# Squares of the gated state-space tiles: from ScalarE to GpSimd

## What was changed

GpSimd multiplies each gated tile with itself and writes `xconv`; ScalarE's square is removed. The products stand ahead of all other work in GpSimd's program. VectorE's low part waits for the product as well as for the high part.

```diff
                 def u_done(t):
 
                     a.wait_ge(*when(("u", l, t)))
-                    scalar.activation(xconv[:, t, :], mixed[:, t, :], ACT.Square).then_inc(*a.step(("usq", l, t)))
                     a.wait_ge(*when(("retv", l, RET_HEADS - 1)))
                     scalar.activation(mixed_high(t), mixed[:, t, :], ACT.Copy, scale=col(g1, "ssd_norm_g")[:, t:t + 1]).then_inc(*a.step(("h_high", "wo1", l, t)))
...
             for l in range(DEPTH):
+                for t in range(KT):
+                    p.wait_ge(*when(("u", l, t)))
+                    gpsimd.tensor_tensor(xconv[:, t, :], mixed[:, t, :], mixed[:, t, :], ALU.mult).then_inc(*p.step(("usq", l, t)))
+            for l in range(DEPTH):
                 back_lows(l)
...
                 def ssd_low(t):
 
                     v.wait_ge(*when(("h_high", "wo1", l, t)))
+                    v.wait_ge(*when(("usq", l, t)))
                     vector.scalar_tensor_tensor(out=mixed_low[:, t, :], in0=mixed[:, t, :], scalar=col(g1, "ssd_norm_g")[:, t:t + 1], in1=mixed_high(t).bitcast(F32), op0=ALU.mult, op1=ALU.subtract).then_inc(*v.step(("h_low", "wo1", l, t)))
```

## What the kernel has to compute

```python
def _layer(x, c, positions, norm_g, w_ada, ...):
    ...
    y = _ssd(xs, dt, A, Bm, Cm) + d_skip[:, None] * xs
    ssd = _rmsnorm(y.reshape(b, L, SSD_WIDTH).astype(x.dtype) * jax.nn.silu(z), ssd_norm_g)
    ...
    mixed = jnp.concatenate([ret.astype(x.dtype), ssd.astype(x.dtype), fox.astype(x.dtype)], axis=-1)
    out = mixed @ w_out
    return x + gate[:, None, :] * out

def _rmsnorm(t, gain=None):
    t32 = t.astype(jnp.float32)
    t32 = t32 * lax.rsqrt(jnp.mean(t32 * t32, axis=-1, keepdims=True) + EPS)
    ...
```

## Baseline

| what | before |
|---|---|
| time, median of 3 runs | 2216.54 us (2213.05 to 2217.16) |
| profiled execution | 2213.85 us, span 2212.0 us |
| TensorE matmul (PE) busy | 2159.3 us, 98% |
| VectorE (DVE) busy | 1674.6 us, 76% |
| ScalarE (ACT) busy | 979.6 us, 44% |
| GpSimd (POOL) busy | 109.6 us, 5% |
| squares of line 1691 | 16, median 407 ns, from 180.9 to 482.8 us |

### One profiled run, no edit

How to read it: one execution, slowest core, us unless ns; L and a number is a source line. 1 busy time by engine, 2 the same in 40 slices (tenths; PEclk the granted TensorE clock), 3 DMA queues, 4 the chain that set the end, 5 groups by cost and what they waited for, 6 DMA issues and landing times.

```text
span 2212.0 us, 33808 instructions
## 1 busy us (share of the span) xinstructions
PE 2159.3 (98%) x14082; PEld 1872.2 (85%) x14082; DVE 1674.6 (76%) x3056; ACT 979.6 (44%) x1574; POOL 109.6 (5%) x86
## 2 busy tenths in 40 slices
PE   5999999989999999999999999999999999999999
PEld 4988889978878877778888888867989889999999
DVE  5978889888668686547874899976368767677994
ACT  3448535684433354353222433321344446644552
POOL 0000000000000122210000000000000222100000
PEclk9999999999999999999999999999999999999999
DMA  9864378534331111125552355535542212664553
GB/s 343 276 222 152 115 252 257 163 131 158 92 96 58 58 58 39 39 73 185 180 191 96 124 197 196 197 118 186 162 116 77 77 58 77 181 217 155 191 181 124
DMA packets 280809, 324.53 MB, mean 147 GB/s; under 512 B 28496, under 2 KB 261456, under 8 KB 280528
## 3 DMA queue, kind: packets, MB, share of 16 engines
q1 hardware_dynamic: 280656, 322.36, 45.3%
HBM read 321.29 MB, written 1.05 MB: 146 GB/s over the span
## 4 chain that ended last, share of the span: by engine, by line
PE 87%; DVE 8%; ACT 3%; DMA 1%; issue 1%; POOL 0%; SPq 0%; ACTq 0%; DVEq 0%
PE ps L779 85%; DVE parts L2161 2%; DVE ring L2114 1%; DMA ring<-w_ada_t 1%; ACT w_high L1576 1%; PE ps L1305 1%; ACT hT L1761 0%; DVE arena L2297 0%; DMA c_rows<-c_row 0%; DVE arena L2303 0%; POOL parts L2060 0%; DVE parts L2568 0%; ACT arena L1686 0%; DVE arena L2600 0%; DVE arena L2298 0%
## 5 line engine op out<-in xcount | busy, mean ns | idle before, releaser
L779 PE MATMUL ps<-parts,w_high 128*128 128x256 f32 (+2 forms) x6632 | 1136.4, 321 | 9.6 <-ACT w_high L1576 6.5
L779 PEld LDWEIGHTS ps<-parts,w_high 128*128 128x128 f32 (+1 forms) x6632 | 967.0, 189 | 121.4 <-issue 20.5
L779 PE MATMUL ps<-parts,parts 128*128 128x256 f32 (+1 forms) x3508 | 609.5, 315 | 6.2 <-DVE parts L2386 2.4
L779 PEld LDWEIGHTS ps<-parts,parts 128*128 128x128 f32 x3508 | 509.7, 189 | 56.1 <-DVE parts L2386 3.3
L1576 ACT ACTIVATE w_high<-ring 128x1024 fp32r<-128x1024 f32 (+2 forms) x442 | 439.2, 1011 | 260.6 <-PE ps L779 145.4
L2568 DVE TENSOR_TENSOR parts<-ring,w_high 128x1024 fp32r<-128x1024 f32 (+2 forms) x282 | 323.7, 1154 | 118.1 <-ACT w_high L1576 117.8
L2114 DVE CUSTOM_DVE_ANT_0 ring<-ring,c_rows,cols 128x1024 f32<-128x1024 f32 x144 | 183.0, 1280 | 23.9 <-DMA ring<-ada_w_t 9.1
L2060 POOL TENSOR_TENSOR parts<-ring,w_high 128x512 fp32r<-128x512 f32 x80 | 109.2, 1391 | 1777.9 <-ACT w_high L1576 1777.9
L779 PE MATMUL ps<-arena 128*64 128x256 f32 (+7 forms) x928 | 180.5, 393 | 1.0 <-DVE arena L2765 0.5
L2600 DVE SCALAR_TENSOR_TENSOR arena<-arena,cols 128x512 f32<-128x512 f32 (+1 forms) x240 | 159.5, 664 | 6.2
L779 PEld LDWEIGHTS ps<-arena 128*128 128x128 f32 (+2 forms) x928 | 121.3, 169 | 46.2 <-issue 19.1
(11 more groups left out here) (272 smaller groups left out, 1796.1 us busy)
## 6 DMA issues: line engine op xcount, KB each, us to landing
ring<-w_in SPq DMA_DIRECT2D x118, 1024.0 KB, 5.4
ring<-ada_w_t SPq DMA_DIRECT2D x48, 1024.0 KB, 4.9
ring<-ffn_w_up SPq DMA_DIRECT2D x44, 1024.0 KB, 5.1
ring<-w_ada_t SPq DMA_DIRECT2D x24, 1024.0 KB, 7.7
ring<-w_out SPq DMA_DIRECT2D x16, 1024.0 KB, 5.0
ring<-ffn_w_down SPq DMA_DIRECT2D x16, 1024.0 KB, 5.1
ring<-w_out SPq DMA_DIRECT2D x16, 512.0 KB, 5.1
ring<-w_mlstm_out SPq DMA_DIRECT2D x8, 1024.0 KB, 5.0
```

The source lines that it names most:

```text
L779: return tensor.matmul(o, a, b, start=first, stop=last)
```

## A guess before measuring

The prediction took the state-space loop between VectorE and ScalarE as the bound; 12 delays of 0.46 us, 5.6 us in all, with nothing for the removed squares, gave 2222 us, range 2217 to 2227 us.

## Timing with the edit

New time over old: 1.0020, so close to no change.

With the change the kernel takes 2224.04 us (median of 20 runs, 2213.04 to 2227.14); before it took 2218.02 us (20 runs, 2212.32 to 2222.36). The ratio is 1.0020, with a 95% interval of 1.0011 to 1.0028, so the kernel is slower by 4.4 us (0.0020 x 2218), with 2.4 to 6.2 us in the interval; the two medians lie 6.0 us apart, near its upper end. Single runs of one kernel differ by 10 to 14 us, so two profiled executions can't be subtracted as a whole; the loop of the state-space stage, which repeats to 0.01 us, can.

What follows compares the result with a forecast made beforehand.

Steps and rivals of the forecast that it cites:

- the square on ScalarE: State-space stage: ScalarE already waits 0.78 us for VectorE, so taking away 16 squares mostly lengthens that wait and gains nothing.
- the loop sets the end for about six of eight tiles in a layer: State-space stage, both layers: the VectorE-ScalarE loop sets the end for about six tiles; TensorE stays behind it for the others.
- The case that the forecast named against itself: State-space stage: VectorE operations beside the squares are not held, or TensorE's queued work absorbs most loss; time 2217.5 us.
- later stages give nothing back: After the state-space stage: TensorE is busy almost throughout, so later stages have no room to give the delay back.
- The loss per tile: State-space loop: a GpSimd product of about 0.70 us costs VectorE two thirds of that, about 0.46 us.
- the low part's new wait costs nothing: State-space stage: VectorE's new wait for the square, three tiles later, costs nothing.

## Afterwards

### Why the prediction was nearly right, and where it was off

**What made the kernel slower.** In the state-space stage each tile goes round a loop from VectorE (weights and exponents of two heads) to ScalarE (exponentials, weight split) and back to VectorE's weight split. The GpSimd product of a gated tile starts while VectorE goes on to the weighting of the next heads, which reads two tiles from SBUF, and one operation of this weighting is held up by it: in the loop's first two tiles the one of 128 elements, 0.70 us instead of 0.34, then the one of 256 elements, 0.84 us instead of 0.47. So a tile took 7.73 us instead of 7.37, and 8.12 instead of 7.77 once VectorE also writes the low part of an earlier tile. Twelve such delays of 0.36 us, six in each layer, are 4.3 us; measured were 4.4 us (ratio 1.0020, 1.0011 to 1.0028). With the products of tiles 0 to 4 moved into a gap of 1.53 us in which VectorE waits, the loop was as long as before, 30.29 us for four tiles against 31.71, and the ratio to before was 1.0001 (0.9988 to 1.0014); with every product made twice the four tiles took 33.27 us and the ratio was 1.0046.

**The forecast that the square on ScalarE was worth nothing** held. Before, ScalarE waited 0.78 us for VectorE after its square and copy; without the square it waits 1.45 us. With the square kept on ScalarE and the products made beside it for nothing, the loop was as long as after the change (31.70 and 31.71 us for four tiles).

**The forecast that the loop sets the end for about six of eight tiles in a layer** held: the stage lost 2.2 us in each layer, six times 0.36. Five of them are turns of the loop; the sixth comes at the end of the stage, where the eighth tile's product stretches VectorE's low part of the output weights (layer 0, 1.64 instead of 1.22 us) or an operation ahead of it (layer 1, 1.63 instead of 1.28 us), and TensorE waits. The products of the sixth and seventh tile add nothing on the chain. The case that the forecast named against itself, that VectorE is not held or that TensorE's queued work hides most of the loss, did not come about.

**The forecast that later stages give nothing back** fits what was measured: the 20 runs show 4.4 us in all where the twelve delays make 4.3 us, and the profiled execution, 5.48 us late at 491 us, is 6.41 us late where GpSimd's first subtraction of the second block starts (753.47 instead of 747.06 us). One execution can't show it alone: with the products beside the exponents, and no delay in the loop, layer 1's first weight split also came 3.49 us later than before (436.35 against 432.86 us).

**The loss per tile was mis-sized: 0.46 us was forecast, 0.36 measured.** The forecast took half the 1.40 us of a GpSimd subtraction of 512 elements as the length of a product, and two thirds of that as VectorE's loss, as for two operations beside a train of GpSimd instructions in the second block. The shape of the encounter is another: the VectorE operation that is already under way is not slowed (the low part stayed at 0.48 us), and the product that starts 0.16 us into it is listed with 0.79 us where it takes 0.61 us alone, which fits a wait for that operation. The next VectorE operation pays 0.36 us. The loss was forecast as 5.6 us, and the delays read from the traces make 4.3; the times alone, with 2.4 to 6.2 us in the interval, would not refute the 5.6. That 2222 us lies so near the measured 2224.04 us is in part luck: the three runs of before that it started from had their median at 2216.54 us, 1.5 us under the 2218.02 us of all 20, and the loss was put 1.3 us too high.

**The forecast that the low part's new wait costs nothing** held: with all waits kept and only the products of tiles 0 to 4 moved, the loop was that of before (30.29 us for four tiles).

The Trainium skill, page "SBUF — State Buffer", section "Who interferes with whom", says that a VectorE instruction with two SBUF inputs contends with a GpSimd instruction that reads SBUF, that one with at most one SBUF input outside the two-port modes does not, and that the first to come holds the shared ports for its whole instruction. The traces agree: the weighting went from 0.47 to 0.84 us, the exponents from PSUM stayed at 0.48 and 0.34 us, and the product behind a low part under way took 0.79 instead of 0.61 us. The price that VectorE paid was less than the whole product, 0.36 of 0.61 us.

### What to carry to other kernels

Before work goes from one engine to GpSimd, ask which VectorE operations will run beside it and whether they are on the path: here those that read two tiles from SBUF paid, those that read one tile from PSUM did not, and the saving on the other engine counts only if that engine was not waiting anyway. If the work must go there, a wait on a later VectorE step can move it: here one such wait, placing the products in a gap or beside the exponents, took away the delays of the loop, five of the six in each layer, though even then nothing was gained. Price the encounter by how many operations are stretched and by how much in a trace of the same shapes, not by the share of time that a train of operations lost elsewhere.

### What the runs showed of the hardware

A product of two 128 x 256 float32 tiles on GpSimd took 0.61 us with VectorE idle or working from PSUM, and 0.79 us when it came 0.16 us after the start of a VectorE operation of 0.48 us with two SBUF inputs. In the loop each product of the change stretched one VectorE operation by about 0.36 us, whether that had 256 or 128 elements to a row. At the end of the stage an operation of 1024 elements lost 0.42 us (1.22 to 1.64).

Having two tensors is not the only form that is held. The timeline of the kernel before, second block, has a VectorE operation with a single SBUF tile, first beside GpSimd's subtractions and then with GpSimd idle:

```profile
775.32 1.02 DVE L2727 TENSOR_SCALAR arena<-arena 128x256 f32<-128x256 f32 x1
...
788.54 0.36 DVE L2727 TENSOR_SCALAR arena<-arena 128x256 f32<-128x256 f32 x1
```

It went from 0.36 to 1.02 us. Its 0.36 us are also less than the 0.48 us of the exponent of the same size that reads PSUM. The product of the seventh tile, too, had shortly behind its start an operation with a single SBUF tile, of 128 elements, that took 0.44 us instead of 0.29. The section of the Trainium skill's "SBUF — State Buffer" cited above names the two-port modes as the other case that contends; that these operations ran in one was not tested here.
